# The x-side projections of the second block as a 512-column and a 256-column matmul per weight tile

### Which function is being tuned?

```python
h = rmsnorm(x, norm_mix_pre)
xr, gr, q, k, v, qm, gl = split(h @ w_in)       # 2048, 2048, 2048, 512, 512, 2048, 6144 columns
xc = conv4(xr) + conv_b                         # along time, per channel
r, i = sigmoid(xc @ w_r + b_r), sigmoid(xc @ w_i + b_i)       # 16 blocks of 128 x 128, per direction
log_a = -8 * r * softplus(-lam); a = exp(log_a)
u = sqrt(-expm1(2 * log_a)) * (i * xc)          # h[t] = a[t] h[t-1] + u[t], forward and backward
y_lru = (h_forward + h_backward) * gelu(gr)
q, k = rope(q), rope(k)                         # local attention with v; memory attention with qm
```

### What was edited?

`lru_in`, `lru_gate`, `in_q2`, `in_k2` and `in_qm` (17 bodies, 17 x 64 = 1088 weight tiles) go from `units` to `unit_pairs`. So in each of these bodies:
- PE issues 128 matmuls where it issued 192;
- ACT gets two `half_out` (events 3 and 7), ahead of what else the event holds; the halves go to `late_half`, a view of `gate_rows`, which is free until the branches;
- DVE's two `scaled_out` become two `halves_added` (events 3 and 7) and two `pair_scaled`: the first pair's in event 4, the second's in event 0 of the next body. In `lru_gate` and `in_q2` that event 0 first does the convolution and the scans (`lru`), then `pair_scaled`; at a change of stage `last_pair` comes before them;
- `gelu_gate` moves from event 1 to event 2 and waits for `scaled` (the second pair of the body before included) instead of `evac`;
- DVE's convolution waits for `scaled` of its xr tiles. Counts of the semaphores are worked out from lists, and the up projections use the same ones.

The diff, cut to its core ("..." marks what is left out; the counting, and the same edit for further stages):

```diff
@@ tensor
-                    units(lru_in, b, j, x, rows_before=first_of(b))
+                    unit_pairs(lru_in, b, j, rows_before=first_of(b))
...
                     lru(j, b, 0)
-                    units(lru_gate, b, j, x)
+                    unit_pairs(lru_gate, b, j)
...
@@ scalar
             def gelu_gate(b):
 
-                wait(act, evac[0], b(1, lru_gate.first))
-                wait(act, evac[1], b(1, lru_gate.first))
+                wait(act, scaled, b(2, scaled_before[lru_gate]))
                 t = gr[:, ix(b(4, -4), 4), :]
...
+            def half_kept(g, b, slot):
+                if slot in (3, 7):
+                    half_out(g, b, slot, late_half)
+
             def lru_gate_events(slot, b):
-                if slot == 1 and not (isinstance(b(), int) and b() == 0):
+                half_kept(lru_gate, b, slot)
+                if slot == 2 and not (isinstance(b(), int) and b() == 0):
                     gelu_gate(b)
                 lru(slot, b, 0)
 
             def q2_events(slot, b):
-                if slot == 1 and isinstance(b(), int) and b() == 0:
+                half_kept(in_q2, b, slot)
+                if slot == 2 and isinstance(b(), int) and b() == 0:
                     gelu_gate(At(None, 0, 4))
                 lru(slot, b, 4)
...
@@ vector
+            def pair_scaled(g, dst, b, p):
+
+                wait(dve, evac[p], b(1, g.first + 1))
+                t = dst[:, ix(b(4, 2 * p), 2), :]
+                dve.tensor_tensor(t, t, row(rms[:, 0, :]), ALU.mult).then_inc(scaled, 1)
+
+            def pair_out(g, dst, slot, b):
+                if slot == 0 and not (isinstance(b(), int) and b() == 0):
+                    pair_scaled(g, dst, b.before(), 1)
+                if slot in (3, 7):
+                    halves_added(b, slot, pairs_before[g], dst[:, ix(b(4, 2 * (slot // 4)), 2), :], late_half)
+                if slot == 4:
+                    pair_scaled(g, dst, b, 0)
+
+            def last_pair(g, dst, slot, b):
+                if slot == 0 and isinstance(b(), int) and b() == 0:
+                    pair_scaled(g, dst, At(None, 0, g.bodies - 1), 1)
...
             def lru(slot, b, before):
                 c = b.plus(before)
                 if slot == 0:
+                    wait(dve, scaled, c(1, scaled_before[lru_in] + 1))
                     for n in range(2):
...
             def lru_gate_events(slot, b):
+                last_pair(lru_in, xr, slot, b)
                 lru(slot, b, 0)
-                if slot in (3, 7):
-                    scaled_out(lru_gate, b, slot, gr[:, ix(b(4, 2 * (slot // 4)), 2), :])
+                pair_out(lru_gate, gr, slot, b)
...
```

More of the change, by code:

```diff
@@ L131, in program @@
     ffn2 = [(Gemm(A[f"w_up{c}"], 4), Gemm(A[f"w_down{c}"], 4, unroll=2)) for c in range(4)]
+    middle = (lru_in, lru_gate, in_q2, in_k2, in_qm)
+    pairs_before, gated_bodies = {}, sum(up.bodies for up, _ in ffn1)
+    for g in [up for up, _ in ffn1] + list(middle) + [up for up, _ in ffn2]:
+        pairs_before[g] = 2 * sum(other.bodies for other in pairs_before)
+    scaled_before = {g: pairs_before[g] - gated_bodies for g in middle + tuple(up for up, _ in ffn2)}
     stages = [in_u, in_qk, in_v, mem_k, mem_v, out_attn, glu, out_ssm] + [g for pair in ffn1 for g in pair]
@@ L648, in _ @@
                     lru(j, b, 4)
-                    units(in_q2, b, j, x)
+                    unit_pairs(in_q2, b, j)
             for g in (in_k2, in_v2):
@@ L652, in _ @@
                     for j in range(SLOTS):
-                        units(g, b, j, x, tokens_out=g is in_v2)
+                        units(in_v2, b, j, x, tokens_out=True) if g is in_v2 else unit_pairs(in_k2, b, j)
             pe.wait_ge(rotate2_in, 16)
@@ L1167, in q2_events, with k2_events @@
             def q2_events(slot, b):
-                if slot == 1 and isinstance(b(), int) and b() == 0:
+                half_kept(in_q2, b, slot)
+                if slot == 2 and isinstance(b(), int) and b() == 0:
                     gelu_gate(At(None, 0, 4))
                 lru(slot, b, 4)
+            def k2_events(slot, b):
+                half_kept(in_k2, b, slot)
             def qm_events(slot, b):
+                half_kept(in_qm, b, slot)
                 if slot == 5:
@@ L1179, in lru_in_events @@
             def lru_in_events(slot, b):
+                half_kept(lru_in, b, slot)
                 if isinstance(b(), int) and b() == 0:
@@ L1185, in _ @@
             late = stream(act, in_q2, upper, late, q2_events)
-            late = stream(act, in_k2, upper, late, nothing)
+            late = stream(act, in_k2, upper, late, k2_events)
             late = stream(act, in_v2, upper, late, nothing)
@@ L1332, in squared_upper @@
             def squared_upper(b, p, first):
-                wait(act, scaled, b(2, done + first + p + 1))
+                wait(act, scaled, b(2, scaled_before[ffn2[0][0]] + first + p + 1))
                 act.activation(up_square, up_space, ACT.Square).then_inc(up_sq, 1)
@@ L1731, in f @@
                     if slot in (3, 7):
-                        halves_added(b, slot, 2 * first, ZP[:, 2 + slot - 3:4 + slot - 3, :], ZP[:, 8:10, :])
+                        halves_added(b, slot, pairs_before[g], ZP[:, 2 + slot - 3:4 + slot - 3, :], ZP[:, 8:10, :])
                     if slot == 4:
@@ L1837, in lru_in_events @@
                     block_norms(slot)
-                if slot in (3, 7):
-                    scaled_out(lru_in, b, slot, xr[:, ix(b(4, 2 * (slot // 4)), 2), :])
+                pair_out(lru_in, xr, slot, b)
             def lru(slot, b, before):
@@ L1878, in lru_gate_events @@
             def lru_gate_events(slot, b):
+                last_pair(lru_in, xr, slot, b)
                 lru(slot, b, 0)
[L1880 to L1881 removed]
+                pair_out(lru_gate, gr, slot, b)
             def q2_events(slot, b):
+                last_pair(lru_gate, gr, slot, b)
                 lru(slot, b, 4)
[L1885 to L1886 removed]
+                pair_out(in_q2, q_late, slot, b)
             def k2_events(slot, b):
@@ L1890, in k2_events @@
                     scans(At(None, 0, 7))
+                last_pair(in_q2, q_late, slot, b)
                 if slot == 3:
                     dve.wait_ge(lru_y, 16)
-                if slot in (3, 7):
-                    scaled_out(in_k2, b, slot, k2[:, 2 * (slot // 4):2 * (slot // 4) + 2, :])
+                pair_out(in_k2, k2, slot, b)
             def v2_events(slot, b):
+                last_pair(in_k2, k2, slot, b)
                 if slot in (3, 7):
@@ L1912, in qm_events @@
                     dve.tensor_tensor(k, k, scores2[:, 0, :], ALU.add).then_inc(k_roped, 1)
-                if slot in (3, 7):
-                    scaled_out(in_qm, b, slot, qm[:, ix(b(4, 2 * (slot // 4)), 2), :])
+                pair_out(in_qm, qm, slot, b)
             def local(slot, b):
@@ L1994, in f @@
                     if n == 0:
+                        last_pair(in_qm, qm, slot, b)
                         local(slot, b)
@@ L2090, in f @@
                     if slot in (3, 7):
-                        halves_added(b, slot, 2 * done + first, up_space, up_half)
+                        halves_added(b, slot, pairs_before[g], up_space, up_half)
                     if slot == 4 and first == 0 and isinstance(b(), int) and b() == 0:
```

5 lines of the change are left out of this document (3 added, 2 removed).

### What did one profiled run look like?

One profiled execution on the slowest core, in us unless ns is written; L12 is line 12 of the kernel. 1 busy time (PEld: TensorE's weight loads), 2 busy tenths in 40 slices (PEclk: granted clock), 3 DMA queues, 4 the chain that ended last, 5 costly groups with the idle time before them and its releaser, 6 DMA issues.

```text
span 3254.5 us, 48856 instructions
## 1 busy us (share of the span) xinstructions
PE 3185.6 (98%) x17818; PEld 2759.0 (85%) x17818; DVE 2049.9 (63%) x2417; ACT 1621.8 (50%) x2081; POOL 341.1 (10%) x336
## 2 busy tenths in 40 slices
PE   6999999899999999999999999999999999999998
PEld 6888877788888888899999988888888888888887
DVE  7788888566555656556775666555555655555555
ACT  4444455565444445546873455545444544444453
POOL 3344443000000000002440000000000000000000
PEclk8999999999999999999999999999999999999999
DMA  6544545555555555555555544556655555555554
GB/s 229 171 157 145 158 157 152 177 194 192 189 189 186 193 189 184 164 193 168 175 188 185 177 162 158 181 184 212 201 189 190 166 191 190 189 189 189 191 187 156
DMA packets 172065, 588.87 MB, mean 181 GB/s; under 512 B 19408, under 2 KB 21200, under 8 KB 171280
## 3 DMA queue, kind: packets, MB, share of 16 engines
q1 hardware_dynamic: 162576, 561.28, 52.7%
q0 software_dynamic: 3840, 13.90, 1.3%
q10 hardware_dynamic: 5504, 11.73, 1.0%
HBM read 579.49 MB, written 7.34 MB: 180 GB/s over the span
## 4 chain that ended last, share of the span: by engine, by line
PE 92%; DVE 5%; ACT 2%; issue 1%; DMA 1%; ACTq 0%; POOL 0%; DVEq 0%; SPq 0%
PE gemm_psum L408 17%; PE gemm_psum L359 14%; PE gemm_psum L361 14%; PE gemm_psum L360 14%; PE gemm_psum L410 9%; PE gemm_psum L389 6%; PE gemm_psum L390 6%; PE gemm_psum L391 6%; DVE weights_lo L1378 1%; PE bank_b L420 1%; ACT weights_hi L835 1%; PE bank_s L707 0%; PE bank_b L696 0%; PE bank_s L675 0%; PE bank_y L431 0%
## 5 line engine op out<-in xcount | busy, mean ns | idle before, releaser
L1378 DVE TENSOR_TENSOR weights_lo<-weights,weights_hi 128x1024 fp32r<-128x1024 f32 (+2 forms) x1104 | 1325.4, 1207 | 998.2 <-ACT weights_hi L835 997.3
L835 ACT ACTIVATE weights_hi<-weights 128x1024 fp32r<-128x1024 f32 (+2 forms) x1104 | 1119.4, 1020 | 1333.4 <-PE gemm_psum L361 715.4
L408 PE MATMUL gemm_psum<-x_parts,weights_hi 128*128 128x512 f32 x2432 | 855.7, 397 | 0.0
L410 PE MATMUL gemm_psum<-x_parts,weights_lo 128*128 128x256 f32 x2432 | 681.8, 280 | 0.0
L359 PE MATMUL gemm_psum<-weights_hi,u_hi 128*128 128x512 f32 x1472 | 577.0, 392 | 7.6 <-DVE weights_lo L1378 5.7
L361 PE MATMUL gemm_psum<-weights_lo,u_hi 128*128 128x512 f32 x1472 | 566.8, 385 | 0.0
L360 PE MATMUL gemm_psum<-weights_hi,u_lo 128*128 128x512 f32 x1472 | 566.7, 385 | 0.0
L408 PEld LDWEIGHTS gemm_psum<-x_parts,weights_hi 128*128 128x128 f32 x2432 | 456.5, 188 | 110.6 <-DVE x_parts L2071 0.3
L389 PE MATMUL gemm_psum<-x_parts,weights_hi 128*128 128x256 f32 x1536 | 443.5, 289 | 29.4 <-DVE weights_lo L1378 29.4
L410 PEld LDWEIGHTS gemm_psum<-x_parts,weights_lo 128*128 128x128 f32 x2432 | 459.2, 189 | 0.3
L390 PE MATMUL gemm_psum<-x_parts,weights_hi 128*128 128x256 f32 x1536 | 438.2, 285 | 0.0
(11 more groups left out here) (407 smaller groups left out, 2824.5 us busy)
## 6 DMA issues: line engine op xcount, KB each, us to landing
weights<-in_w_branch SPq DMA_DIRECT2D x192, 512.0 KB, 3.9
weights<-in_w_gu SPq DMA_DIRECT2D x176, 512.0 KB, 3.9
weights<-in_w_up SPq DMA_DIRECT2D x128, 512.0 KB, 4.3
weights<-in_w_down SPq DMA_DIRECT2D x128, 512.0 KB, 4.3
weights<-in_w_dn SPq DMA_DIRECT2D x64, 512.0 KB, 4.3
weights<-in_w_in_qk SPq DMA_DIRECT2D x32, 512.0 KB, 3.8
weights<-in_w_mem_k SPq DMA_DIRECT2D x32, 512.0 KB, 3.9
weights<-in_w_mem_v SPq DMA_DIRECT2D x32, 512.0 KB, 3.8
```

What stands on the lines that cost most here:

```text
L408: pe.matmul(GP[:, 2 * p + n, :], HI[:, j % RING, cols], XS[:, kk, :, :].rearrange("p a t -> p (a t)"), start=first, stop=False)
L410: mm = pe.matmul(GP[:, 2 * p + n, 0:T], LO[:, j % RING, cols], XS[:, kk, 0, :], start=False, stop=end)
L835: act.activation(HI[:, j % RING, 0:g.kt * GC], RAW[:, j % RING, 0:g.kt * GC], ACT.Copy)\
L1378: dve.tensor_tensor(LO[:, j % RING, cols], RAW[:, j % RING, cols], HI[:, j % RING, cols].bitcast(f32), ALU.subtract).then_inc(lo_done, 1)
```

### What were the times without the change?

| | |
|---|---|
| median of 3 runs | 3253.22 us (3252.34 to 3254.8) |
| the profiled execution | 3256.17 us, its span 3254.5 us |
| PE busy | 3185.6 us (98%) |
| PEld busy | 2759.0 us (85%) |
| DVE busy | 2049.9 us (63%) |
| ACT busy | 1621.8 us (50%) |
| POOL busy | 341.1 us (10%) |
| granted TensorE clock, mean | 0.994 |
| stages of the change (`lru_in` to `in_qm`) | 1386.2 to 1833.2 us of the span |

### Did it help?

Run time stayed within half a per cent, up by 0.46%.

The changed kernel takes 3270.83 us (median of 5 runs, 3268.86 to 3271.06) against 3254.8 us (5 runs) for the kernel before beside it: ratio 1.0046, 95% interval [1.0035, 1.0058]. That is 16 us slower; 13 were forecast.

A forecast was written before the change was run, and what follows sets the result against it. PE, with 92% of the chain of waits, was taken as the bound. Eight recurrence bodies go from 211.8 to 231.3 us, 19.5 more, less 6.5 gained elsewhere: 13 us slower, 3266 us, range 3256 to 3275.

The forecast's parts named there:

- Ring A: Recurrence bodies with a gelu: closed chain of waits over ACT (20.6 us) and DVE (10.3), 31.0 us a body.
- Ring B: Recurrence bodies without a gelu: closed chain of waits over ACT, DVE and PE's slot 3, 27.8 us a body.
- ring C: Not in the prediction: recurrence bodies, chain over DVE's convolution and scans, POOL's products, ACT's tanh and exp, DVE's low parts.
- The gain outside: Nine bodies without recurrence matmuls: lru_in 3.1 us, in_qm 3.4, in_k2 nothing; 6.5 us gained, 3.4 at the lower bound.
- the faster of the two paces: PE's weight tiles: 0.347 us each, 22.19 us a body, 0.85 us shorter; the other bound was 0.43 us shorter.
- the count of the rings' bodies: Eight recurrence bodies: the first at 25.6 us, four at 31.0, three at 27.8.
- PE's floor: Recurrence bodies if nothing but PE mattered: 22.19 + 3.44 = 25.6 us a body.
- PE's lead: Recurrence bodies: the buffer ring is 1.7 us ahead of PE, used up once and taken off the sum.
- All hidden: Rival, 12%: the ring of four buffers swallows the delays and all 17 bodies gain; 3239 us, or 3246 at 0.43.
- The gelu's wait off the ring: Rival, 8%: DVE scales before ACT's gelu needs it, so gelu bodies also run at 27.8 us; 3253 to 3258.
- The clock: Rival, 8%: PE's idle time lowers its clock in recurrence bodies, 1.7 us each; 3278 us if in seven, 3271 in three.

The follow-up runs named there:

- e5: The kernel before with one wait added: ACT's sigmoids in event 3 wait for PE's slot 3 of the same body; 3264.56 us, 1.0031.
- e6: The kernel before with the gelu moved to event 2 and made to wait for DVE's scans of that body; 3266.42 us, 1.0037.
- e1: The changed kernel with DVE scaling the second pair in event 7 instead of event 0 of the next body; 3263.35 us, 1.0028.
- e2: The changed kernel with ACT doing the sigmoids before half_out in event 3; 3265.83 us, 1.0034.
- e3: The changed kernel with both reorderings, those of e1 and e2, together; 3253.93 us, 0.9997 to the kernel before.
- e8: e4 with one unused float32 256-column matmul added before slot 1 of the first body in five up projections; 3239.73 us, 0.9955.
- e4: The changed kernel with the pair form only in lru_in, in_k2 and in_qm, lru_gate and in_q2 as before the change; 3245.9 us, 0.9976.
- e7: e4 with PE's pair form also in the eight recurrence bodies, ACT and DVE as before, one product left out; 3245.34 us, 0.9972.

### Why was the prediction right, and where its terms were off?

**The mechanism held.** Ring A: 31.0 us forecast, 31.14 to 31.17 measured in three bodies, and from one gelu's table to the next 31.15 (1521.71, 1552.86, 1584.02). Ring B: 27.8 forecast, 27.98 to 28.13 measured; the 0.3 is the stretch from the convolution's end to `half_out`, for which I had 1.7 + 2.8 and 0.2, and which takes 4.98 (1638.26 to 1643.24). e5 has the same stretch 0.9 longer than given. e5 and e6 close a ring each and lengthen the bodies that the theory names; e1 and e2 open one each and shorten them, e2 less than expected, because ring C (27.87 us in e3) lay only 0.3 us under ring B.

**The gain outside** was forecast at 6.5 us. `lru_in` and `in_qm` gave 6.7 at 22.19 us a body, the faster of the two paces, as assumed; my reason for it (the foreign matmuls in the first body) is what e8 bears out for stages without the recurrence. `in_k2` cost 0.3 where I counted nothing.

**The step that failed** is the count of the rings' bodies: "4 x 31.0", with `in_q2`'s first body in ring A, and 25.6 for `lru_gate`'s first. The table loads of the last two gelus in the changed kernel:

```profile
1584.02 1.28 ACT L1137 ACT_TABLE_LOAD   x1 [7.84 <-DVE projections L1855]
...
1607.32 1.28 ACT L1137 ACT_TABLE_LOAD   x1
```

The fourth gelu waits for nothing. At the change of stage `last_pair` stands ahead of the convolution, not behind it; I had described that and not used it. So ring A closes in three bodies. And `lru_gate`'s first body is not at PE's floor: `half_out` ahead of its sigmoids starts ring B there (27.78; 25.64 in e2, where only that order is undone). One ring A too many was 3.2 us too much, and a ring B left out 2.2 too little. Put right with the forecast's own prices, 3 x 31.0 + 5 x 27.8 = 232.0 us without the 1.7 us for PE's lead, 230.3 with it, against 231.3 forecast and 233.4 measured. So the mistakes mostly hid each other, which is luck; that the sum came within 3 us is not all the rings' merit. Whether the lead should be taken off stays open: the first step from convolution to convolution was 29.64 us in a body of 27.78, so PE did use up 1.9 us there, but on a step longer than ring B.

**The rivals.** All hidden: out by the result, and ring C at 26.7 us shows that PE's floor of 25.6 could not be held there at all. The forecast did not see that; it had PE as the next limit and missed ring C, which a step from convolution to convolution in the kernel before would have shown. The gelu's wait off the ring: out, it waited 6.3 to 7.8 us, three times. The clock: it did fall twice, in `lru_gate`'s bodies 1 and 2 (0.94 and 0.95 over them), and the third body at 1.00 took as long. The start of body 1 and of body 3:

```profile
1506.85:1511.00 4.15, 4.15 (x15) 3.58 (x16) 3.94 (x5) 4.12 (x6) 0.00 (x0) 0.59 0.71 236
1569.16:1573.00 3.84, 3.84 (x21) 3.36 (x22) 3.84 (x5) 3.81 (x6) 0.00 (x0) 1.00 0.65 194
```

That answers to "covered as long as PE has that slack". Ahead of bodies 1, 2 and 3 and of `in_q2`'s first, PE had been idle for 1.98, 2.63, 2.59 and 2.58 us. The granted clock fell to the lower level of 1.2 GHz behind the first two and stayed at 2.4 GHz behind the other two. On the Trainium skill's rule that idle gaps put the array back to half rate (TensorE: Matmul & The Clock Gate, "HAM oscillation — how this bites in real kernels"): this trace agrees in two of these four gaps, and neither fall cost time. The Trainium skill's fixed cost of 2.5 ns for a matmul (same page, "Wait — 56ns, not 53.3ns?") would, by an estimate, have made `lru_in`'s body 22.88 us (23.04 less 64 x 2.5 ns); it is 22.19.

**What stays open:** ring C grew from 26.7 us before to 27.87 in e3, and the scaling is 0.73 of that. What of the other 0.45 is new work and what is DVE being slower beside POOL was not separated; the two low parts that took 3.3 us there took 2.9 in the kernel before.

### What carries over to other kernels?

When engines run written-out programs in order, ask of a new wait not how long it is but whether the chain behind it comes back to it within one body. If it does and its length is above the body's, it becomes the body's, and a ring of buffers hides it only until the lead is used up; add up that chain before the change. An engine at 98% is not proof that it is the only limit: here a second ring, even 0.2 us longer, stood behind PE, and most of the saving on PE could not have been had. Such a ring shows in the trace before the change, when one of its steps is timed from body to body. The edit paid where the neighbours had room (e4), and was best made there only.

### What was not expected of the hardware?

A stream of alternating 512- and 256-column matmuls has two paces, 353 and 347 ns a pair, and in the up projections keeps the one it is in to the end of the stage. One 256-column float32 matmul put in between switched five stages from the slower to the faster (22.61 to 22.19 us a body); the body that holds it took 22.66. In e7 the pairs went the other way behind the recurrence's matmuls, so the rule of the switch stays open. The kernel that has this and the pair form only outside the recurrence (e8) is the fastest of the study, 3239.73 us, 0.45% under the kernel before.
